# Order of ScalarE's copies in an inverse, order of products over TensorE's quarters, and a token-major end of a mixture of experts

### Which function is being tuned?

```python
def moe_swiglu(h, w_router, b_router, w_gu, w_down):
    ...
    top_logit, top_idx = lax.top_k(logits, TOP_K)
    top_w = jax.nn.softmax(top_logit, axis=-1)
    combine = jnp.sum(jax.nn.one_hot(top_idx, N_EXPERTS, dtype=jnp.float32) * top_w[..., None], axis=1).astype(h.dtype)
    out = jnp.zeros_like(hf)
    for e in range(N_EXPERTS):
        out = out + combine[:, e:e + 1] * swiglu(hf, w_gu[e], w_down[e])
    return out.reshape(B, T, D)

def rwkv_scan(r, w, k, v, kk, a, S0):
    def step(S, inp):
        r_t, w_t, k_t, v_t, kk_t, a_t = inp
        S = (S * w_t[:, :, None, :]
             - jnp.einsum('bhvk,bhk->bhv', S, kk_t)[..., None] * (kk_t * a_t)[:, :, None, :]
             + v_t[..., None] * k_t[:, :, None, :])
        return S, jnp.einsum('bhvk,bhk->bhv', S, r_t)
    ...

x = x + ga2 * ff
return rmsnorm(x, g_final)
```

### Which lines change?

- `first_inverse` orders its two products of a matrix pair by quarter (`heads`) and no longer by `h`, and `double` at the last level has the two loops exchanged, so that consecutive products fall on the two diagonal quarters of TensorE in turn.
- ScalarE's `doubled` is cut into `turned_copies` (`T`) and the rest (`X`, `Z`), and preparation steps move between the two; `decays` is cut into its two exponentials, and VectorE's first products wait for the first of them alone.
- Each token's two rows are ordered by place in the table. The lower one, which cannot be of the last expert, is gathered when the last but one expert is stored, and weighed on VectorE during the last expert. At the end `x` is transposed to token-major form, only the other row is gathered, and VectorE weighs, adds and scales by token; ScalarE squares with a running sum. The gate `ga2` is turned to a row by way of memory, the final gain is loaded as a row, and `y` is stored token-major.

```diff
@@ -805,7 +809,7 @@
                 sp.wait_ge(y_ready, c + 1)
-                sp.dma_start(A["y"][:, :, c * P:(c + 1) * P], hn2[:, :, c * P:(c + 1) * P]).then_inc(out_done, 16)
+                sp.dma_start(A["y"][c], hnt[:, c]).then_inc(out_done, 16)
             sp.wait_ge(out_done, 48 + 16 * CH)
@@ -914,11 +918,14 @@
+                pool.wait_ge(yo_stored, 48 * NE)
+                for c in range(CH):
+                    pool.indirect_dma_start(hnt[:, c], None, A["rows"][0:(NE - 1) * CAP], rows(0, c),
+                                            bounds_check=(NE - 1) * CAP - 1).then_inc(low_in, 16)
                 pool.wait_ge(yo_stored, 48 * (NE + 1))
                 for c in range(CH):
-                    for k in range(2):
-                        pool.indirect_dma_start((hnt, out2)[k][:, c], None, A["rows"], rows(k, c),
-                                                bounds_check=NE * CAP - 1).then_inc(gathered[c], 16)
+                    pool.indirect_dma_start(out2[:, c], None, A["rows"], rows(1, c),
+                                            bounds_check=NE * CAP - 1).then_inc(gathered[c], 16)
@@ -1344,8 +1351,7 @@
                         v = PAIRS[i][r][k]
-                        for h in range(2):
-                            ts = token(v, h)
+                        for ts in heads:
                             m = pe.matmul(PS[ts, 2 * i + r, k * HD:(k + 1) * HD], LTm[ts, 0, v], eye_of(ts), start=True, stop=True)
@@ -1371,14 +1377,16 @@
                 for k in range(len(PAIRS[i][0])):
-                    for r in range(2):
-                        v = PAIRS[i][r][k]
+                    if lv < 64:
+                        for r in range(2):
+                            v = PAIRS[i][r][k]
+                            for h in range(2):
+                                m = pe.matmul(PS[token(v, h), 2 * i + r, k * HD:(k + 1) * HD], turned_inverse(v, h), BY[heads[r], beside(v, h)], start=True, stop=True)
+                    else:
                         for h in range(2):
-                            by = BY[heads[r], beside(v, h)]
-                            if lv < 64:
-                                m = pe.matmul(PS[token(v, h), 2 * i + r, k * HD:(k + 1) * HD], turned_inverse(v, h), by, start=True, stop=True)
-                            else:
-                                m = pe.matmul(PS[heads[r], 2 * i + (r ^ h), k * HD:(k + 1) * HD], by, turned_inverse(v, h), start=True, stop=True)
+                            for r in range(2):
+                                v = PAIRS[i][r][k]
+                                m = pe.matmul(PS[heads[r], 2 * i + (r ^ h), k * HD:(k + 1) * HD], BY[heads[r], beside(v, h)], turned_inverse(v, h), start=True, stop=True)
                 inv_pe.done(m, f"X{lv}{i}" if lv < 64 else f"Z{lv}{i}")
@@ -1575,6 +1583,9 @@
                 m.then_inc(xg_t, 1)
+                if i == 0:
+                    pe.wait_ge(ada_done, len(GROUPS))
+                    pe.transpose(PS[0:2 * KT, 3, 0:P], mods[:, 1, 5].rearrange("p kt s -> p (kt s)"), cst("ident")).then_inc(xg_t, 1)
             n0 = slab_n["pe"]
@@ -1702,25 +1720,16 @@
-                def chunk_sum(c):
-                    pe.wait_ge(tok_sq, c + 1)
-                    if c > 1:
-                        pe.wait_ge(tok_ln, c - 1)
+                for c in range(CH):
+                    if c == 2:
+                        pe.wait_ge(yo_act, 2 + 2 * NE)
+                    if c == 3:
+                        pe.wait_ge(yo_dve, 2 + 2 * NE)
+                    if c > 3:
+                        pe.wait_ge(outs_used, c - 3)
                     for kt in range(KT):
-                        m = pe.matmul(tok_stats(c), cst("ones"), hn2[:, kt, c * P:(c + 1) * P], start=kt == 0, stop=kt == KT - 1)
-                    m.then_inc(tok_sum, 1)
-
-                for c in range(CH):
-                    pe.wait_ge(combine, 2 * c + 2)
-                    for half in range(2):
-                        if c > 1:
-                            pe.wait_ge(outs_used, 2 * (c - 2) + half + 1)
-                        for t in range(4):
-                            m = pe.transpose(out_bank(c, half)[:, t], hnt[:, c, (4 * half + t) * P:(4 * half + t + 1) * P], cst("ident"))
-                        m.then_inc(outs_t, 1)
-                    if c:
-                        chunk_sum(c - 1)
-                chunk_sum(CH - 1)
+                        m = pe.transpose(turned_at(c, kt), x[:, kt, c * P:(c + 1) * P], cst("ident"))
+                    m.then_inc(outs_t, 1)
@@ -1934,6 +1943,8 @@
                 prep_act.done(act.activation(T5, T6, ACT.Exp, scale=-DECAY), f"e1{d}")
+
+            def growths(j, d):
                 prep_act.done(act.activation(T6, T6, ACT.Exp, scale=DECAY), f"e2{d}")
@@ -1967,11 +1978,13 @@
-            def doubled(j, lv):
+            def turned_copies(j, lv):
                 for i in range(3):
...
                     inv_act.done(act.activation(pairs_of_group(XX[:, :, 1], i), src, ACT.Copy), f"T{lv}{i}")
+
+            def doubled(j, lv):
                 for i in range(3):
@@ -1991,8 +2004,10 @@
             decays(0, 0)
+            growths(0, 0)
             chunk_ends(0, 0)
             decays(0, 1)
+            growths(0, 1)
             chunk_ends(0, 1)
@@ -2003,20 +2018,30 @@
                     rates(j + 1, "w")
+                turned_copies(j, 4)
+                if nxt:
                     key_square(j + 1)
...
                     rates(j + 1, "a")
+                turned_copies(j, 8)
                 doubled(j, 8)
...
                     decays(j + 1, 0)
+                turned_copies(j, 16)
+                if nxt:
+                    growths(j + 1, 0)
                     chunk_ends(j + 1, 0)
                 doubled(j, 16)
+                turned_copies(j, 32)
                 doubled(j, 32)
...
                     decays(j + 1, 1)
+                    growths(j + 1, 1)
                     chunk_ends(j + 1, 1)
+                turned_copies(j, 64)
+                if nxt:
                     gate(j + 1)
@@ -2049,6 +2074,8 @@
             act.activation(e12, e12, ACT.Exp).then_inc(exp_done, 1)
+            act.wait_ge(xg_t, 2)
+            act.activation(ga2_turned[0:2 * KT], PS[0:2 * KT, 3, 0:P], ACT.Copy).then_inc(exp_done, 1)
             act.wait_ge(routes_ready, 1)
@@ -2098,39 +2125,30 @@
+                act.wait_ge(exp_done, 2)
+                act.dma_start(A["ga2_s"], ga2_turned[0:2 * KT]).then_inc(rows_moved, 16)
                 for i in (0, 2):
-                    act.wait_ge(xg_t, i + 1)
+                    act.wait_ge(xg_t, i + 1 + (i > 0))
                     src = PS[:, (1, 2, 6, 7)[i], :].rearrange("p (t n) -> p t n", t=2)[:, :, 0:CAP]
...
                 fetch(1)
+                act.wait_ge(rows_moved, 16)
+                act.dma_start(ga2_row.rearrange("p kt s n -> p (kt s n)"), A["ga2_s"].rearrange("a n -> (a n)").partition_broadcast(P)).then_inc(rows_moved, 16)
+                act.dma_start(gf_row, A["gf_row"].partition_broadcast(P)).then_inc(rows_moved, 16)
                 with act.Fori(0, NE - 2) as e:
...
-                def first_row(c):
-                    act.wait_ge(gathered[c], 32)
-                    act.activation(hnt[:, c], hnt[:, c], ACT.Copy, scale=p1[:, c:c + 1]).then_inc(weighted, 1)
-
-                def token_root(c):
-                    cols = rstd[:, c * P:(c + 1) * P]
-                    act.wait_ge(tok_sum, c + 1)
-                    act.activation(cols, tok_stats(c), ACT.Ln, bias=cst("eps"), scale=1.0 / D).then_inc(tok_ln, 1)
-                    act.wait_ge(tok_ln, c + 1)
-                    act.activation(cols, cols, ACT.Exp, scale=-0.5).then_inc(tok_std, 1)
-
-                for c in range(3):
-                    first_row(c)
                 for c in range(CH):
-                    if c:
-                        token_root(c - 1)
-                    act.wait_ge(x_done, 2 * c + 2)
-                    act.activation(hn2[:, :, c * P:(c + 1) * P], x[:, :, c * P:(c + 1) * P], ACT.Square).then_inc(tok_sq, 1)
-                    if c + 3 < CH:
-                        first_row(c + 3)
-                token_root(CH - 1)
+                    act.wait_ge(summed, c + 1)
+                    act.activation(hn2[:, 0:2].rearrange("p a n -> p (a n)")[:, 0:D], out2[:, c], ACT.Square, accum_out=token_ms[:, c:c + 1]).then_inc(tok_steps, 1)
+                    act.wait_ge(tok_steps, 3 * c + 1)
+                    act.activation(token_ms[:, c:c + 1], token_ms[:, c:c + 1], ACT.Ln, bias=cst("eps"), scale=1.0 / D).then_inc(tok_steps, 1)
+                    act.wait_ge(tok_steps, 3 * c + 2)
+                    act.activation(token_ms[:, c:c + 1], token_ms[:, c:c + 1], ACT.Exp, scale=-0.5).then_inc(tok_steps, 1)
@@ -2662,11 +2680,12 @@
                 prep_dve.done(dve.tensor_tensor(T8, gk[:, j] if d else T8, T0, ALU.mult), f"b{d}")
-                prep_act.wait(dve, f"e2{d}", j)
+                prep_act.wait(dve, f"e1{d}", j)
```

(133 more changed lines are left out.)

### What did one profiled run look like?

How to read it: one execution, slowest core, us unless ns; L and a number is a source line. 1 busy time by engine, 2 the same in 40 slices (tenths; PEclk the granted TensorE clock), 3 DMA queues, 4 the chain that set the end, 5 groups by cost and what they waited for, 6 DMA issues and landing times.

```text
span 2670.0 us, 55500 instructions
## 1 busy us (share of the span) xinstructions
PE 2466.1 (92%) x24709; PEld 1881.7 (70%) x24709; DVE 1136.3 (43%) x2036; ACT 552.2 (21%) x1051; POOL 213.1 (8%) x142
## 2 busy tenths in 40 slices
PE   6999889999999989997888888889899999999995
PEld 3666566777776757755777776676789878987794
DVE  4534687544454366747555566537300000000004
ACT  3101222100010010015444545541201000000002
POOL 0000240000000000002222121220100000000001
PEclk9999999999999989998999999999999999999997
DMA  8640133312121213220000000003356565656554
GB/s 356 263 187 32 48 121 133 149 63 79 63 95 46 81 37 123 103 95 6 23 23 23 23 23 5 22 23 144 139 209 225 208 219 205 237 196 220 202 207 152
DMA packets 59008, 320.90 MB, mean 120 GB/s; under 512 B 8368, under 2 KB 17968, under 8 KB 28208
## 3 DMA queue, kind: packets, MB, share of 16 engines
q1 hardware_dynamic: 46304, 281.32, 29.3%
q10 hardware_dynamic: 9040, 19.67, 2.0%
q0 software_dynamic: 3456, 16.78, 1.6%
HBM read 288.38 MB, written 29.36 MB: 119 GB/s over the span
## 4 chain that ended last, share of the span: by engine, by line
PE 83%; DVE 8%; ACT 4%; issue 2%; DMA 2%; SPq 0%; POOL 0%; DVEq 0%; ACTq 0%; POOLq 0%
PE PS L992 36%; PE PS L1639 17%; PE PS L1663 6%; PE PS L1664 3%; PE PS L1254 2%; PE PS L1322 1%; PE PS L1379 1%; PE PS L1362 1%; PE PS L1349 1%; PE PS L955 1%; PE PS L1445 1%; PE PS L662 1%; DMA arena<-in_k 1%; ACT arena L1968 1%; PE PS L1268 1%
## 5 line engine op out<-in xcount | busy, mean ns | idle before, releaser
L992 PE MATMUL PS<-arena,ring 128*128 128x320 f32 x2680 | 743.7, 436 | 17.0 <-DVE arena L2597 11.9
L992 PEld LDWEIGHTS PS<-arena,ring 128*128 128x128 f32 x2680 | 510.1, 191 | 238.2 <-issue 17.4
L1639 PE MATMUL PS<-arena,ring 128*128 128x192 f32 x2816 | 461.4, 327 | 3.8 <-issue 3.8
L1639 PEld LDWEIGHTS PS<-arena,ring 128*128 128x128 f32 x2816 | 459.1, 191 | 6.7 <-issue 6.7
L2871 DVE TENSOR_TENSOR arena<-arena,PS 128x192 f32<-128x192 f32 x88 | 31.3, 356 | 435.6 <-ACT arena L2081 435.6
L1663 PE MATMUL PS<-ring,arena 128*128 128x512 f32 (+1 forms) x384 | 154.6, 559 | 0.0
L992 PE MATMUL PS<-arena 128*128 128x320 f32 x536 | 151.1, 432 | 0.0
L992 PEld LDWEIGHTS PS<-arena 128*128 128x128 f32 x536 | 101.9, 190 | 42.4
L1663 PEld LDWEIGHTS PS<-ring,arena 128*128 128x128 f32 x384 | 71.7, 190 | 73.6 <-issue 71.9
L2081 ACT ACTIVATE arena<-PS 128x192 f32<-128x192 f32 x88 | 29.1, 330 | 420.7 <-PE PS L1639 420.7
L2714 DVE TENSOR_TENSOR arena<-const,PS 128x512 f32<-128x512 f32 x144 | 79.0, 594 | 71.3 <-PE PS L1362 36.6
(11 more groups left out here) (352 smaller groups left out, 3152.0 us busy)
## 6 DMA issues: line engine op xcount, KB each, us to landing
ring<-in_k SPq DMA_DIRECT2D x145, 1024.0 KB, 4.9
arena<-in_k SPq DMA_DIRECT2D x47, 1024.0 KB, 11.2
ring<-in_exd SPq DMA_DIRECT2D x32, 1408.0 KB, 5.9
ring<-in_ffd SPq DMA_DIRECT2D x8, 1408.0 KB, 6.3
rkv_s<-arena ACTq DMA_DIRECT2D x24, 320.0 KB, 4.2
expert_rows<-arena POOLq DMA_DIRECT2D x4, 1536.0 KB, 10.4
x<-in_x SPq DMA_DIRECT2D x2, 2560.0 KB, 9.5
expert_rows<-arena ACTq DMA_DIRECT2D x8, 512.0 KB, 2.6
```

The source lines that it names most:

```text
L992: m = pe.matmul(out, lhs[:, k], rhs[:, k], start=k == 0, stop=k == count - 1)
L1639: m = pe.matmul(PS[:, k % 4, t * CAP:(t + 1) * CAP], w[:, kt, t * P:(t + 1) * P], xe[:, kt], start=kt == 0, stop=kt == KT - 1)
```

### What were the times without the change?

| what | before |
|---|---|
| median of three runs | 2672.03 us |
| profiled execution: time, span | 2671.8 us, 2670.0 us |
| busy: TensorE matmul, weight load | 2466.1 us, 1881.7 us |
| busy: VectorE, ScalarE, GpSimd | 1136.3 us, 552.2 us, 213.1 us |
| chain that ended last, by engine | PE 83%, DVE 8%, ACT 4%, issue 2%, DMA 2% |
| mean granted TensorE clock | 0.976 |

### What did the forecast say?

It took a different engine to set the end in each of three places, with TensorE pacing the inverse but waiting on ScalarE, and VectorE heavy in the tail: 2672 - 15 - 5 - 14 + 1 = 2639 us, range 2625 to 2654.

### What happened to the run time?

Run time went down by 1.5%.

The changed kernel takes 2632.92 us (median of four runs, 2630.19 to 2640.97) against 2674.48 us before on the same chip: a ratio of 0.9853, 95% interval 0.9839 to 0.9866, or 39 us less. The prediction was 2639 us.

A forecast was written before the change was run, and what follows sets the result against it.

The forecast's parts named there:

- ScalarE's order: Eight inverse rounds: next-round preparation goes behind the copies TensorE awaits, freeing 2.05 us in seven rounds; 15 us off.
- the gate copy: ScalarE's preparation in a round's chain: 0.70 us, itself behind VectorE; moving it might free somewhat more than 14.4 us.
- the square and the exponential: ScalarE's preparation for the next round: 0.72 us and 0.63 us, put behind the copies under TensorE's doublings.
- Alternating quarters: Inverse's opening products (48 ns each) and last doubling (32 ns): alternating two diagonal quarters takes 5 us off.
- The end: Tail: low rows handled under the last expert, half the gathers, 19 us at most against 31; 14 us off.
- The 1 us for more routing work ahead of the experts: Before the experts: the added routing work was to cost 1 us.
- The strongest way to a slower kernel: VectorE awaiting low rows stalls TensorE some 25 us, while level-closing copies come late: 2680 us; slower given 0.03.

### Why was the prediction right?

- **ScalarE's order: right in its mechanism, and the largest single cause, but sized too small.** The prediction took three steps that prepare the next round (a square, an exponential and a gate copy), which ScalarE did ahead of the copies that TensorE waits for. It added their durations, 2.05 us in each of seven rounds, and took 15 us off. With that order alone changed the kernel took 2648.35 us where the kernel before took 2673.84 us beside it, 24 us less by the ratio (19.5 to 28.9), and in its trace the seven rounds take 504 us where they took 525, as in the changed kernel. That is the main cause of the 39 us; the end is the other, and the order over quarters no measurable part.
- **The step that was sized too small is the gate copy.** Ahead of the lower doublings TensorE's weight loads stood idle 9.8 us less, near the 9.5 us that the square and the exponential had been given (these two were not run alone). Ahead of the last doubling they stood idle 10.4 us less, where the gate copy had been given 0.70 us a round, 4.9 us. It lasts no longer than that, but ScalarE stood idle 10.0 us ahead of the seven gate copies, waiting for VectorE, and the copies that TensorE needed stood behind: a step that itself waits costs its wait too. With the gate copy alone moved the kernel became 12.6 us faster (7.8 to 17.4); in its trace the seven rounds became 7.2 us shorter. The better term could be read before the result, from that idle time of ScalarE or from the 11.8 us that TensorE's weight loads waited for it ahead of the last doubling. The words "or somewhat more because the gate copy also waits" were right, with too small a number.
- **Alternating quarters: wrong.** Two groups of products, those that open the inverse and those of its last doubling, use only two quarters of TensorE's array, 64x64 each. The prediction saw them at 48 and 32 ns a product, against 18 ns in the lower doublings on four quarters, took the difference for a loss by order, and gave alternating 5 us. Alone it left the kernel between 4.0 us faster and 2.1 us slower, with 80 opening products at 2.55 us in either order. Two things were read together that are separate. One is the number of quarters: at a granted clock of 1.00, 80 products took about 2.5 us on two quarters in each of the three orders in which these kernels ran them with at most two in a row on one quarter, and 1.42 us on four. The other is the clock: 80 opening products of the kernel before took 2.55 us, 32 ns each, in a round at 1.00, and 4.53 us in a round at 0.50, the level of 1.2 GHz. At 2.55 us the eight rounds would have taken 20.4 us of the 30.8 us; the rest of the 48 ns is the clock. That order can matter was shown by runs of up to eight on one quarter, 52 us slower.
- The Trainium skill, page "TensorE: Matmul & The Clock Gate", section "The mechanism", says that a weight load overlaps products in flight only when their row groups differ. The runs agree: with a neighbour on the other quarter, which has other rows, within two places 80 products take 2.55 us, and with eight in a row on one quarter 3.95 us. The Trainium skill, page "TensorEngine Tiling (Array Packing)", section "Key Properties", says that different tiles can load weights and multiply in parallel; 80 products in 1.42 us on four quarters and about 2.5 us on two agree.
- **The end: right, sized 4.7 us too small.** Of 14 us predicted, the traces show 18.7 us, and with the new end alone the kernel became 19 us faster (14.2 to 24.1). VectorE's stretch behind the gather fell by 14.0 us, from 33.4 to 19.4 us, near the 12 us that the prediction drew from five chunks of three operations (31 us less 19). The rest had been given too little. The first gathered row is worked on 3.8 us sooner: the rows it needs are in 8.8 us after the last expert product and not 11.3, since one gather and not two must land (with two in the new form it was 11.0 us), and no copy by ScalarE stands between, 1.3 us with its hand-over. The last store is 0.9 us shorter. What made most of it was the early gather: with the low rows fetched and weighed at the end, in the same token-major form, the end took 44.9 us, where it takes 31.2 us with the early gather and took 49.9 us before.
- **The 1 us for more routing work ahead of the experts: did not show.** From the last opening products of the rounds to the first expert product it is 157.4 us in the changed kernel and 158.9 us with the new end alone; without the new routing it was 159.6 us before, and 157.0 to 158.3 us in three kernels that changed only the inverse.
- **The strongest way to a slower kernel did not come true, in either half.** One half was that VectorE, waiting inside the last expert for the rows gathered early, would stall TensorE: from the first expert product to the last it took 701 us in both kernels. The other was that the copies that close a level would come late: TensorE's weight loads for the next corrections waited 3.1 us for them in both.

That the forecast of 2639 us came within some 6 us of 2632.92 us is in part luck. By the traces the copies' order gave 20.2 us in place of 15, the end 18.7 in place of 14, and the routing cost nothing in place of 1, which is 10.9 us more than forecast; the quarters gave nothing in place of 5, and that error hid nearly half of the others. Measured alone, the two gains add up to 43 us (24 and 19), against 39 us together; their intervals of about 5 us each allow that.

### What carries over to other kernels?

On an engine that works in program order, price a step ahead of a critical copy by the wait it brings in as well as by its own duration: read the idle time of the engine that waits for the copy, and move the step behind the copy if the waiting engine's next work covers it. At the end of a kernel, look for operands that are complete before the last producer runs (here the lower of two expert rows), and fetch and combine them under that producer. Before reordering products over the quarters of TensorE, compare a rate with another at the same number of quarters and the same granted clock.

### What did the runs show of the hardware that was not expected?

The kernel with up to eight products in a row on one quarter, in the opening products and the last doubling of each inverse, lost 52 us, and at full clock the order itself accounts for less than half of them. At a granted clock of 1.00 the opening products of a round went from 2.55 to 3.95 us and 77 products of a last doubling from 2.48 to 3.80 us; over eight rounds that makes an estimated 22 us. These two groups of products grew by 41 us. The granted clock was also lower: 0.91 over the rounds, where the other kernels had 0.96 to 0.98. These are stretches of the windows view of PE in that kernel, before and in the last doubling of its first round (start and end, length, busy, granted clock, DMA):

```profile
1263.00:1268.20 5.20, 3.52 (x134) 1.00 0.02 5
1268.20:1274.00 5.80, 5.79 (x79) 0.57 0.01 3
```

The 77 products that took 3.80 us in a later round took 6.05 us here. Until then the engine had run at 1.00 (corrections round four quarters, then transposes, then 1.47 us of waiting for ScalarE), and it stayed busy through the stretch in which the clock fell; 0.57 of full speed is a mix of the two levels, most of it at the lower, 1.2 GHz. In the kernel before, the same doubling kept 1.00 in all eight rounds.

This fall cannot be put down to the runs of eight alone. In the kernel with the token-major end alone, whose inverse is that of the kernel before, the last doubling fell as well, in four of eight rounds. The first of them in the timeline and in the windows view of PE:

```profile
1268.58 4.03 PE L1388 MATMUL PS<-arena 64*64 64x64 f32 x77 [1.47 <-ACT arena L1982]
```

```profile
1268.60:1272.70 4.10, 4.10 (x89) 0.58 0.02 4
```

The wait ahead of it is the same 1.47 us, and the same 77 products took 2.48 us in the kernel before. Why the clock falls there in one execution and not in another, and how much of the lower clock the longer runs on one quarter bring about, the runs do not show.
